# Products behind the norms with input blocks outermost, norm, map and split by pairs, last down product in halves

### What is the reference?

```python
# first block, layer 0
x = layer_norm(ALPHA*x + g1*conv_module(x*sc1 + sh1), ...)   # conv_module ends in layer_norm, silu, @ w_out
x = layer_norm(ALPHA*x + g2*swiglu(x*sc2 + sh2, w13, w2), ...)
# layer 1
k, v = (x*kv_scale + kv_shift) @ w_kv ;  q = (x*sc1 + sh1) @ w_q
x = layer_norm(ALPHA*x + g1*(attention(q, k, v) @ w_o), ...)
x = layer_norm(ALPHA*x + g2*moe_swiglu(x*sc2 + sh2, 8 experts, top 2), ...)
# second block
x = layer_norm(x, ln_in_g, ln_in_b)
# w_in product (rwkv, attention and gate columns), two branches, w_out, layer_norm
x = layer_norm(A2*x + hier_moe(x, 32 experts, top 2), ...)
x = layer_norm(A2*x + sigmoid(x @ ple_gate) * (p @ ple_proj), ...)

def layer_norm(x, g, b):
    xc = x - mean(x);  return xc * rsqrt(mean(xc*xc) + eps) * g + b
```

### What was edited?

Six things are changed.

- A new function `columns_by_block` runs one or two weight units with the input block in the outermost loop: for each input block, both units and both output blocks. It is used for the first unit behind the convolution's norm and of the feed-forward layer, and for the first two of the keys, of the second block's input product (`rw`) and of the last gate (`pg`).
- `ln` on VectorE may take a `low` argument: then map and low part of each pair of blocks follow the normalization of that pair and the next, and no longer all four.
- For the keys, units 2 and 3 are split at earlier places in ScalarE's and VectorE's order (3 on VectorE only).
- The last down product of a mixture goes bank by bank; each bank is split, and scattered, when it is done.
- `keep_busy(24)` ahead of the convolution is `keep_busy(12)`.
- The biases of a turned row (`turn kv`) move behind the feed-forward layer's low parts.

```diff
@@ down(n): last one bank by bank
-                for h in range(2):
+                order = [(h, c) for h in range(2) for c in range(2)] if n < m.N - 1 else \
+                    [(h, c) for c in range(2) for h in range(2)]
+                for h, c in order:
...
+                    if c:
+                        finish(last, i, f"{nm} down {n}")
+                    elif n == m.N - 1 and h:
+                        last.then_inc(pe.tick(f"{nm} down half"), 1)
...
             down(m.N - 1)
-            eng.wait_ge(*T.at(f"{nm} y {m.NG - 1}"))
-            scatter(m.NG - 1, range(8))
+            for c in range(2):
+                eng.wait_ge(*T.at(f"{nm} y {m.NG - 1} {c}"))
+                scatter(m.NG - 1, range(4 * c, 4 * c + 4))
...
             def y_hi(g):
-                eng.wait_ge(*T.at(f"{nm} down {(g + 1) * m.per - 1}"))
                 for c in range(2):
+                    eng.wait_ge(*T.at(f"{nm} down half" if g == m.NG - 1 and c == 0 else f"{nm} down {(g + 1) * m.per - 1}"))
...
@@ TensorE
+            def columns_by_block(named, Xh, Xl, fresh):
+
+                ns = [at_unit[key] for key, _ in named]
+                banks = [take(pe, job) for _, job in named]
+                for k in range(KT):
+                    pe.eng.wait_ge(*T.at(f"hi {fresh} {k // 2 if fresh == 'convo' else k}"))
+                    pe.eng.wait_ge(*T.at(f"lo {fresh} {k // 2}"))
+                    for n, b, (_, job) in zip(ns, banks, named):
+                        if k == 0:
+                            ready(n)
+                        wh, wl = weights(n)
+                        for blk in range(2):
+                            o, cs = b[:, blk * S:(blk + 1) * S], slice(blk * P, (blk + 1) * P)
+                            mm(o, wh[:, k, cs], Xh[:, k, :], start=(k == 0 and blk == 0), stop=False,
+                               skip_group_check=True)
+                            mm(o, wh[:, k, cs], Xl[:, k, :], start=False, stop=False, skip_group_check=True)
+                            last = mm(o, wl[:, k, cs], Xh[:, k, :], start=False, stop=(k == KT - 1),
+                                      skip_group_check=True)
+                        if k == KT - 1:
+                            unit_end(last, n, job)
...
-            keep_busy(24, "C")
+            keep_busy(12, "C")
...
-                columns(("conv_out", j), f"out0 {j}", Gh, Gl, None if j else "convo")
-                if j == 0:
+                if j:
+                    columns(("conv_out", j), f"out0 {j}", Gh, Gl)
+                else:
+                    columns_by_block([(("conv_out", 0), "out0 0")], Gh, Gl, "convo")
...
-                columns(("ffn a", j), f"ffn a {j}", Hh, Hl, None if j else "ffnin")
+                if j:
+                    columns(("ffn a", j), f"ffn a {j}", Hh, Hl)
+                else:
+                    columns_by_block([(("ffn a", 0), "ffn a 0")], Hh, Hl, "ffnin")
...
-            for j in range(4):
-                columns(("k", j), f"k {j}", Hh, Hl, None if j else "kv")
+            columns_by_block([(("k", j), f"k {j}") for j in range(2)], Hh, Hl, "kv")
+            for j in range(2, 4):
+                columns(("k", j), f"k {j}", Hh, Hl)
...
-            for j in range(8):
-                columns(("rw", j), f"rw {j}", Hh, Hl, None if j else "b2")
+            columns_by_block([(("rw", j), f"rw {j}") for j in range(2)], Hh, Hl, "b2")
+            for j in range(2, 8):
+                columns(("rw", j), f"rw {j}", Hh, Hl)
...
-            for j in range(4):
-                columns(("pg", j), f"pg {j}", Hh, Hl, None if j else "ple")
+            columns_by_block([(("pg", j), f"pg {j}") for j in range(2)], Hh, Hl, "ple")
+            for j in range(2, 4):
+                columns(("pg", j), f"pg {j}", Hh, Hl)
...
@@ ScalarE
             affine_hi("kv", "ln1", Hh)
+            split_hi(act, at_unit[("k", 2)])
...
@@ VectorE
-            def ln(name, even=None, hole=None):
+            def ln(name, even=None, hole=None, low=None):
...
                     if even and h:
                         map_even(2 * h - 2)
+                    if low:
+                        if h:
+                            low_pair(*low, h - 1)
+                        map_pair(low[0], low[1], h)
                 if even:
                     map_even(6)
+                if low:
+                    low_pair(*low, 3)
...
-            ln("ln0", None, lambda: split_lo(dve, at_unit[("ffn a", 0)]))
-            affine_lo("ffnin", tD, Hl, Hh, lambda: biased("turn kv", [(2, 0), (2, 1)]))
+            ln("ln0", None, lambda: split_lo(dve, at_unit[("ffn a", 0)]), ("ffnin", tD, Hl, Hh))
             T.mark("Hl ffn", *dve.last)
             split_lo(dve, at_unit[("ffn b", 0)])
+            biased("turn kv", [(2, 0), (2, 1)])
...
-            ln("ln1")
+            ln("ln1", low=("kv", tD, Hl, Hh))
             dve.stage = "attn"
-            affine_lo("kv", tD, Hl, Hh)
             T.mark("Hl kv", *dve.last)
+            split_lo(dve, at_unit[("k", 2)])
             biased("turn 1 1", [(1, 1)])
...
             affine_lo("q", tB, Gl, Gh)
             T.mark("Gl q", *dve.last)
+            split_lo(dve, at_unit[("k", 3)])
             affine("ln_g", "ln_b", 1)
...
-            ln("ln4")
-            affine_lo("b2", xT, Hl, Hh)
+            ln("ln4", low=("b2", xT, Hl, Hh))
...
-            ln("ln6")
+            ln("ln6", low=("ple", xT, Hl, Hh))
             dve.stage = "ple"
-            affine_lo("ple", xT, Hl, Hh)
```

More of the change, by code:

```diff
@@ L1302, in down @@
                     eng.wait_ge(*T.at(f"{nm} selT 1"))
-                for h in range(2):
+                order = [(h, c) for h in range(2) for c in range(2)] if n < m.N - 1 else \
+                    [(h, c) for c in range(2) for h in range(2)]
+                for h, c in order:
                     i = m.unit(n, 4 + h)
                     wh, wl = (w.rearrange("p (k n) -> p k n", n=D) for w in halves(i))
[L1306 to L1317, removed]
+                    o, ns = bank[DOWN + c][:, :], slice(512 * c, 512 * c + 512)
+                    for k in range(2):
+                        begin = first and h == 0 and k == 0
+                        end = n % m.per == m.per - 1 and h == 1 and k == 1
+                        mm(o, mh_hi[:, 2 * h + k, :], wh[:, k, ns], start=begin, stop=False, skip_group_check=True)
+                        mm(o, mh_lo[:, 2 * h + k, :], wh[:, k, ns], start=False, stop=False, skip_group_check=True)
+                        last = mm(o, mh_hi[:, 2 * h + k, :], wl[:, k, ns], start=False, stop=end,
+                                  skip_group_check=True)
[3 more added lines that the diff above has]
+                        last.then_inc(pe.tick(f"{nm} down half"), 1)
             def gate_slots():
@@ L1661, in y_lo @@
                        xg_hi[:, g, 4 * c:4 * c + 4, :].bitcast(F32), ALU.subtract).then_inc(dve.tick(f"{nm} y {g}"), 1)
+                    T.mark(f"{nm} y {g} {c}", *dve.last)
             for n in range(m.N):
@@ L2877, in halves_lo, with map_pair, low_pair, affine_lo @@
                     tt(dst[:, s, :], src[:, s, :], hi[:, s, :].bitcast(F32), ALU.subtract).then_inc(dve.tick(f"lo {name} {j}"), 1)
-            def affine_lo(name, f, dst, hi, behind_first=None):
-                for j in range(4):
[L2882 to L2890, removed]
+            def map_pair(name, f, j):
+                dve.eng.wait_ge(*dve.own())
+                for k in (2 * j, 2 * j + 1):
+                    g, b = affine_of(name, k)
+                    ts(f[:, k, :], tA[:, k, :], g, b, ALU.mult, ALU.add).then_inc(dve.tick(), 1)
+            def low_pair(name, f, dst, hi, j):
+                s = slice(2 * j, 2 * j + 2)
+                dve.eng.wait_ge(*T.at(f"hi {name} {2 * j + 1}"))
+                dve.eng.wait_ge(*dve.own())
+                tt(dst[:, s, :], f[:, s, :], hi[:, s, :].bitcast(F32), ALU.subtract).then_inc(dve.tick(f"lo {name} {j}"), 1)
+            def affine_lo(name, f, dst, hi):
+                for j in range(4):
+                    map_pair(name, f, j)
+                    low_pair(name, f, dst, hi, j)
             def fold_in(name):
```

### Where does the old version spend its time?

How to read it: one execution, slowest core, us unless ns; L and a number is a source line. 1 busy time by engine, 2 the same in 40 slices (tenths; PEclk the granted TensorE clock), 3 DMA queues, 4 the chain that set the end, 5 groups by cost and what they waited for, 6 DMA issues and landing times.

```text
span 2315.9 us, 36497 instructions
## 1 busy us (share of the span) xinstructions
PE 2225.8 (96%) x14806; PEld 1910.1 (82%) x14806; DVE 1719.8 (74%) x1680; ACT 1378.0 (60%) x1296; POOL 88.3 (4%) x164
## 2 busy tenths in 40 slices
PE   7999999998999999999999999998998897999997
PEld 6778999887788888888888888887997796888887
DVE  3865444656789888888888888875586467899954
ACT  3244334545677777777777777764564335777743
POOL 7400000001000000000000000000000000000000
PEclk9999999999999999999999999999999899999999
DMA  9785754676599999999999999995640232999930
GB/s 334 231 276 185 255 184 164 205 232 200 189 344 393 376 366 376 367 376 369 372 370 372 373 368 372 370 347 41 199 143 8 93 128 92 374 369 367 375 116 19
DMA packets 339968, 618.80 MB, mean 267 GB/s; under 512 B 24813, under 2 KB 165944, under 8 KB 339800
## 3 DMA queue, kind: packets, MB, share of 16 engines
q1 hardware_dynamic: 338992, 616.13, 76.2%
q10 hardware_dynamic: 808, 0.30, 0.1%
HBM read 614.26 MB, written 1.05 MB: 266 GB/s over the span
## 4 chain that ended last, share of the span: by engine, by line
PE 75%; DVE 3%; ACT 2%; issue 1%; DVEq 0%; ACTq 0%
PE bank L1281 11%; PE bank L1282 11%; PE bank L1283 11%; PE bank L1313 6%; PE bank L1315 6%; PE bank L1311 6%; PE bank L2191 4%; PE bank L2192 4%; PE bank L2193 4%; PE bank L1254 1%; PE bank L1291 1%; PE bank L600 1%; PE bank L1345 1%; PE bank L2284 1%; PE bank L2275 1%
## 5 line engine op out<-in xcount | busy, mean ns | idle before, releaser
L1396 DVE TENSOR_TENSOR ring_lo<-ring_raw,ring_hi 128x2048 fp32r<-128x2048 f32 x432 | 988.2, 2291 | 137.9 <-ACT ring_hi L1389 137.5
L1389 ACT ACTIVATE ring_hi<-ring_raw 128x2048 fp32r<-128x2048 f32 x432 | 827.8, 1920 | 297.4 <-PE bank L1283 181.3
L1281 PE MATMUL bank<-ring_hi,xg_hi 128*128 128x512 f32 x1152 | 456.3, 396 | 5.8 <-DVE ring_lo L1396 3.6
L1282 PE MATMUL bank<-ring_hi,xg_lo 128*128 128x512 f32 x1152 | 449.6, 390 | 0.0
L1283 PE MATMUL bank<-ring_lo,xg_hi 128*128 128x512 f32 x1152 | 449.4, 390 | 0.0
L2191 PE MATMUL bank<-Hh,ring_hi 128*128 128x256 f32 x1032 | 298.9, 290 | 13.4 <-DVE Hl L2890 7.9
L476 DVE TENSOR_TENSOR ring_lo<-ring_raw,ring_hi 128x2048 fp32r<-128x2048 f32 (+1 forms) x96 | 217.8, 2280 | 124.7 <-ACT ring_hi L458 117.3
L2193 PE MATMUL bank<-Hh,ring_lo 128*128 128x256 f32 x1032 | 294.9, 286 | 0.0
L2192 PE MATMUL bank<-Hl,ring_hi 128*128 128x256 f32 x1000 | 286.1, 286 | 0.0
L1281 PEld LDWEIGHTS bank<-ring_hi,xg_hi 128*128 128x128 f32 x1152 | 216.4, 188 | 51.3 <-ACT ring_hi L1389 4.0
L1283 PEld LDWEIGHTS bank<-ring_lo,xg_hi 128*128 128x128 f32 x1152 | 216.3, 188 | 46.8
(11 more groups left out here) (496 smaller groups left out, 2751.3 us busy)
## 6 DMA issues: line engine op xcount, KB each, us to landing
ring_raw<-in_moe_w SPq DMA_DIRECT2D x672, 512.0 KB, 5.1
ring_raw<-in_ada_w SPq DMA_DIRECT2D x96, 512.0 KB, 5.4
ring_raw<-in_ffn_w SPq DMA_DIRECT2D x66, 512.0 KB, 5.0
ring_raw<-in_exp_gate SPq DMA_DIRECT2D x64, 512.0 KB, 4.7
ring_raw<-in_exp_up SPq DMA_DIRECT2D x64, 512.0 KB, 4.8
ring_raw<-in_exp_down SPq DMA_DIRECT2D x64, 512.0 KB, 4.7
ring_raw<-in_w_in SPq DMA_DIRECT2D x42, 512.0 KB, 5.0
ring_raw<-in_conv_in_w SPq DMA_DIRECT2D x16, 512.0 KB, 8.8
```

The source lines that it names most:

```text
L1281: mm(o, xg_hi[:, g, kk, :], wh(k), start=(kk == 0), stop=False)
L1282: mm(o, xg_lo[:, g, kk, :], wh(k), start=False, stop=False)
L1389: nc.scalar.activation(ring_hi[:, at % SPLIT, :], ring_raw[:, n % RAW, :], ACT.Copy)\
L1396: nc.vector.tensor_tensor(ring_lo[:, at % SPLIT, :], ring_raw[:, n % RAW, :], ring_hi[:, at % SPLIT, :].bitcast(F32), ALU.subtract).then_i ...
```

### What were the times without the change?

| | before |
|---|---|
| median of 3 runs, us | 2320.7 |
| profiled execution, time / span, us | 2317.63 / 2315.9 |
| granted TensorE clock, mean | 0.986 |
| TensorE matmul busy | 2225.8 us, 96% |
| VectorE busy | 1719.8 us, 74% |
| ScalarE busy | 1378.0 us, 60% |
| TensorE waits on the input's low part (L2890) | 7.9 us in 6 waits |
| TensorE waits on the end of a mixture's split (L1660) | 4.0 us in 2 waits |

### Faster or slower?

Change in run time: -0.47%.

The change takes 2313.8 us (median of 11 runs) against 2326.6 us of the kernel before in runs beside it. The ratio is 0.9953, with a 95% interval of 0.9937 to 0.9968: faster by 0.47%, some 11 us. The forecast was 16 us. One of the 11 runs took 3670.1 us at a mean granted clock of 0.556; it is left out of the ratio, which compares fast runs with fast runs.

A forecast was written before the change was run, and what follows sets the result against it. TensorE was taken to bound the kernel, waiting for VectorE behind norms; terms 2.9 + 3.4 + 3.0 + 2.8 + 4.4 + 1.5 = 18 us, less 2 for slow stretches, against 2320.7 gave 2304.7 us, range 2296 to 2314.

The forecast's parts named there:

- the feed-forward layer: The feed-forward layer's one unit stays bound by the producer; only its second output block stops trailing: 1.5 us gained.
- The last gate: Behind the last gate's norm TensorE starts about 1.3 us earlier and the waits inside go: 2.9 us gained.
- The second block's input: At the second block's input product, two units look the same as at the last gate: 3.4 us gained.
- The convolution's output: At the convolution's output, one unit stays bound by the producer; only the second output block stops trailing: 1.5 us gained.
- The keys: At the keys the third unit's 2.40 us wait goes, the fourth waits about 2.5 us: net gain 2.8 us.
- The mixtures' ends: At both mixtures' ends, wait and slow scatter shrink and what follows shifts: 2.4 us first, 2.0 second, 4.4 together.
- The halved filler: The shorter filler ahead of the convolution frees perhaps 1.5 us.
- The strongest way to the other side: Late ring slots and low clock in seven places cost about 3 us each, 21 in all: 2325 us; no own chance.

### Why the prediction fell short: mainly one step of the sum was wrong

The forecast was 2304.7 us, 16 us faster; measured were 2313.8 us, 11 us faster by the ratio. The time lies just inside the range that was stated, 2296 to 2314, but the gain of 0.47% is less than the 0.5% that was held most likely. That the time still lies inside is no merit of the step that failed: other parts made up for some of it. The main cause of the shortfall is one step: the feed-forward layer was put down as 1.5 us gained, and the change lost 7.1 and 6.4 us there in its two traces. The biases of a turned row were moved behind the layer's low parts on VectorE, and TensorE takes the bank that they free before it starts the layer: it waits 9.0 us, and the layer's first unit ends 6 to 7 us later behind the norm than in the kernel before. With the biases put back behind the first low part, and nothing else changed, the kernel took 2303.1 us instead of 2315.6, and the stage gained 1.0 us; moved alone in the kernel before, they made it some 7 us slower (2330.0 us, ratio 1.0030). The gain itself comes from the other parts: the last down products in halves alone gave a ratio of 0.9976, and the block order with the interleaved norms, biases early, 0.9951. With the biases early and all else as in the change the ratio is 0.9908: without this one step the gain would have been 0.9%, somewhat more than the 0.7% forecast.

What failed was the reading of a releaser. In the kernel before, the layer's first matmul was already released by the biases and not by the low part (the timeline names `mods`, 1.18 us); the prediction treated that start like the one behind the last gate, released by a low part, and passed over the moved line: the bank's release stood in its sum at nothing. The program asks for that bank ahead of the layer's first unit, though its first product into it comes four units later; whether asking for it later would do as well was not tried. The Trainium skill, page "PSUM — Partial Sum Buffer", section "PSUM bank collisions raise a hardware error", asks for semaphores per bank (or bank and quadrant), since the hardware itself neither arbitrates nor stalls. The trace agrees so far that the wait is one by semaphore for a bank, 9.0 us long; no run here shows a collision.

Point by point:

- **The last gate** (2.9 us forecast): right. TensorE starts 1.1 us earlier after the square root, the waits between pairs go, and the stage from that norm to the next gives 3.4 us in all four traces with the new order.
- **The second block's input** (3.4 us): right in mechanism; 1.0 and 2.9 us in the two traces of the change, 3.1 with the biases early and 3.3 with only block order, norms and early biases. The trace with 1.0 had a lower clock later in that stage.
- **The convolution's output** (1.5 us): 2.2 us in four traces, somewhat more than forecast.
- **The keys** (2.8 us): mis-sized. A wait of 2.40 us gone and one of 2.5 come leave nothing between them; the gain had to come from the first two units. They do end about 3.3 us earlier, but the fourth unit's low part came 3.9 us late where 2.5 were forecast, and its 48 matmuls then took 7.3 us instead of 5.8 at the low clock. The stage gained 0.3 us, lost 0.8 in the second trace. Its split waits on ScalarE behind the copy of the first unit, which waits for the queries' low parts; the slot, which the prediction named too, was free some 6 us before that split began (432 and 438.10). Without the earlier splits it is worse: a wait of 6.3 us at the third unit and 3.3 us lost.
- **The mixtures' ends** (4.4 us): right. With only the last down products, their splits and scatters in halves, 2.7 us at the first and about 2.3 us at the second by the rows, 5.6 us by the ratio. Not all of the first 2.7 need be the halves': behind the same wait of 2.01 us the scatter's matmuls ran 0.21 us apart in the kernel before, but 0.12 apart with only block order, norms and early biases, and ScalarE's next split began 2.33 and 1.75 us behind the scatter's start; some 0.6 us may be the clock's.
- **The halved filler** (1.5 us): not seen. In the three traces with the filler at 12, the stage up to the convolution's norm took 150.1 to 151.5 us, in the four with 24, 149.8 to 152.8. In two of the three with 12, TensorE was done with the filler earlier and then waited, 1.5 and 1.3 us, at the convolution's first product; in those with 24 it doesn't.
- **The strongest way to the other side** (21 us lost at the low clock in seven places, which makes 2325.7 us and not 2325) did not come: in the first trace of the change its places ran at the low clock only behind the 9.0 us of idle time and, for about 3 us, at the fourth key unit. Nor did late ring slots cost: behind the pairs of the second block's input and of the last gate, TensorE does not wait for the third unit.

In the change, a stretch in which TensorE did nothing had a granted clock of 0.51, that is 1.2 GHz, and the work behind it ran at a mean of 0.68 over 9 us. The Trainium skill, page "TensorE: Matmul & The Clock Gate", section "What's actually happening", states these two levels, 1.2 and 2.4 GHz, set by how busy the array was lately; the trace agrees, with matmul starts 0.21 and 0.12 us apart.

Left open: by the traces the feed-forward stage accounts for 7.3 to 8.1 of the 12.5 us between the change and the kernel with the biases early. The runs of the latter showed a mean clock of 0.986 to 0.991, those of the change 0.982 to 0.987; that more stretches at the low clock make up the rest fits, but no run separates it.

### What carries over to other kernels?

Before an operation is moved down an engine's order because its result is needed late, look up what it frees: here two reads of a bank, 0.23 us in all, cost 7 us or more since TensorE's program waits for that bank ahead of its next unit. In the trace of the kernel before, read the releaser of each first matmul by name; where it isn't the one the change speeds up, the change helps there only as far as that one comes earlier too, and it can hurt. Where two units are taken together and end earlier, look where the next splits stand: at the keys a wait of 6.3 us stood at the third unit with its split where it was, and one of 3.9 us at the fourth with both pulled forward. At the last gate no such wait came.

### What did the runs show of the hardware that was not expected?

The same kernel, in two executions, differed by 2 to 4 us in single stages, and the low clock fell on other stretches. At the same place of the second mixture, one trace of the change ran 20 us at 0.83 (us, busy time of TensorE, granted clock, transfers):

```profile
1944.03:1964.03 20.00, 20.00 (x95) 0.83 0.43 159
```

and the other at 1.00:

```profile
1945.81:1965.81 20.00, 18.21 (x103) 1.00 0.43 160
```

The stage took 350.7 us in the first and 348.5 in the second. A term of 2 us in such a stage is not to be read from one pair of traces; the end of a stage, row by row, still is.
